# Layer 0's slots begin with the filling matmuls; input loads reordered, more staging buffers, three tail weights pre-rounded to 16 bits

**Trace summary.** The page is one execution under the profiler, slowest core; times in us unless marked ns, Lnnn a source line. Parts: engine busy times, 40 slices in busy tenths (PEclk is TensorE's granted clock), DMA queues, the critical chain, the costliest instruction groups (busy, mean ns, idle before and its releaser), DMA issues.

```text
span 2132.0 us, 42990 instructions; the slowest of 8 cores (2081.6 to 2132.0 us)
## 1 busy us (share of the span) xinstructions
PE 1865.8 (88%) x14744; PEld 976.1 (46%) x14888; DVE 825.0 (39%) x1912; ACT 775.8 (36%) x1085; POOL 680.3 (32%) x1254
## 2 busy tenths in 40 slices
PE   3798888889787999999999988888565999999997
PEld 2455555555444444444444455444222444444443
DVE  3665554666536211121124435555344121111134
ACT  4555454555535212111123325666432212121132
POOL 4753443454403333323343011011011423333332
PEclk9899898999989999999999999999797999999999
DMA  9645564565536410303044444444658312103012
GB/s 233 111 85 104 106 98 73 108 116 115 110 89 103 95 40 1 79 1 79 1 62 72 89 95 78 85 89 93 118 64 68 60 40 40 40 11 69 1 70 99
DMA packets 214915, 164.72 MB, mean 77 GB/s; under 512 B 155536, under 2 KB 197680, under 8 KB 210224
## 3 DMA queue, kind: packets, MB, share of 16 engines
q0 software_dynamic: 11952, 75.90, 20.4%
q1 hardware_dynamic: 200448, 77.68, 19.1%
q10 hardware_dynamic: 2304, 8.39, 1.3%
HBM read 170.13 MB, written 32.01 MB: 95 GB/s over the span
## 4 chain that ended last, share of the span: by engine, by line
PE 69%; DMA 15%; issue 5%; DVE 5%; POOL 2%; SPq 2%; ACT 2%; DVEq 0%; POOLq 0%; ACTq 0%
PE ps L1377 22%; PE pf L1359 11%; PE po L1359 11%; DMA akv<-kv 5%; DMA B<-on 5%; PE pf L1219 5%; PE po L1293 4%; PE pf L1433 2%; PE ps L1256 2%; DMA A<-xn 2%; PE pf L1426 2%; PE pf L1227 2%; PE pf L1422 2%; PE ps L1470 2%; PE po L1504 1%
## 5 line engine op out<-in xcount | busy, mean ns | idle before, releaser
L980 DVE TENSOR_TENSOR h<-ps,h 128x1024 f32<-128x1024 f32 x136 | 166.6, 1225 | 730.9 <-PE ps L1377 730.9
L1122 ACT ACTIVATE pt<-ps 128x1024 bf16<-128x1024 f32 (+2 forms) x312 | 300.1, 964 | 273.5 <-PE ps L1256 200.7
L1141 ACT ACTIVATE rl<-po 128x512 f32<-128x512 f32 (+1 forms) x160 | 84.9, 532 | 490.5 <-PE po L1359 484.0
L1219 PE MATMUL pf<-wqkv,A 128*128 128x384 bf16 x1088 | 238.6, 340 | 2.6 <-DVE kv L878 2.2
L1293 PE MATMUL po<-vx,pt 128*128 128x129 bf16 x2176 | 180.5, 227 | 63.5 <-DVE oc L888 62.6
L735 POOL TENSOR_TENSOR h1a<-rl 128x512 bf16<-128x512 f32 (+1 forms) x160 | 148.3, 928 | 255.4 <-ACT rl L1141 253.5
L735 POOL TENSOR_TENSOR h1b<-rl 128x512 bf16<-128x512 f32 (+1 forms) x160 | 145.3, 913 | 255.1 <-ACT rl L1141 254.4
L1293 PEld LDWEIGHTS po<-vx,pt 128*128 128x128 bf16 x2176 | 152.8, 101 | 116.9 <-issue 85.5
L1188 ACT ACTIVATE pt<-ps 128x768 bf16<-128x768 f32 (+2 forms) x184 | 155.2, 866 | 112.6 <-DVE ps L1013 68.0
L1141 ACT ACTIVATE rl<-pf 128x512 f32<-128x512 f32 (+1 forms) x160 | 85.3, 533 | 153.4 <-PE pf L1359 137.3
L629 POOL TENSOR_TENSOR kv<-tc,ts 128x128 f32<-128x128 f32 x136 | 62.0, 456 | 247.7 <-DVE ts L873 230.4
(11 more groups left out here) (138 smaller groups left out, 2553.6 us busy)
## 6 DMA issues: line engine op xcount, KB each, us to landing
akv<-kv SPq DMA_DIRECT2D x136, 128.0 KB, 2.6
y<-ys SPq DMA_DIRECT2D x17, 512.0 KB, 2.6
cv<-cavx POOLq DMA_DIRECT2D x8, 1040.0 KB, 16.2
ck<-cakt POOLq DMA_DIRECT2D x8, 1024.0 KB, 10.3
w1a<-w_ff POOLq DMA_DIRECT2D x4, 2048.0 KB, 18.9
w2a<-w_ff POOLq DMA_DIRECT2D x4, 2048.0 KB, 13.7
w1b<-w_ff POOLq DMA_DIRECT2D x4, 2048.0 KB, 14.7
w2b<-w_ff POOLq DMA_DIRECT2D x4, 2048.0 KB, 13.3
```

The costliest lines, as they stand in the source:

```text
L980: e.tensor_tensor(h[:, t, :], PS[k % 2][:].rearrange("p a n -> p (a n)"), h[:, t, :], ALU.add).then_inc(*hadd_done[l].up())
L1122: e.activation(out=PT[g % 3][:, :, 0:n], in_=PS[g % 2][:, :, 0:n], func=AF.Exp, scale=0.125).then_inc(*exp_done.up())
L1141: e.activation(out=RL[fc % 2][:, 0:n], in_=ring4(k)[:, 0:n], func=AF.Relu).then_inc(*relu_done[l].up())
L1219: ins = e.matmul(PF[:, q % 2, 0:384], A[:, kc, t * 128:(t + 1) * 128], W[u % 2][:, kc, :], start=(kc == 0), stop=(kc == 7))
```

**Timings so far.**

| what | value |
|---|---|
| time, median of 3 runs | 2112.96 us (2112.26 to 2121.81) |
| the profiled execution | 2134.27 us, span 2132.0 us (core 2, the slowest) |
| spans of the eight cores | 2081.6 to 2132.0 us |
| mean granted clock, die 0 and die 1 | 0.965 and 0.964 |
| PE busy over the span | 1865.8 us (88%) |
| VectorE / ScalarE / GpSimd busy | 825.0 / 775.8 / 680.3 us |
| ScalarE's exponentials in layer 0 (312), mean of one | 964 ns |
| DMA | 164.72 MB, mean 77 GB/s |
| PE busy, 100 to 600 us (layer 0's slots) | 423.36 of 500 us, granted clock 0.88 to 0.98 |
| PE busy, 760 to 1080 us (first MLP) | 318.42 of 320 us, granted clock 1.00, DMA share 0.17 |
| PE busy, 1200 to 1640 us (layer 1's attention) | 334.97 of 440 us, granted clock 0.91 |

**Reference program.**

```python
# h: 17 tiles of 128 rows x 1024 on each core, fp32 residual stream
# layer 0
hn = rmsnorm(h, g_attn[0]); q, k, v = split(hn @ w_a_qkv[0], 3)
q, k = rope(q), rope(k)                      # k, v are outputs too, in fp32
p = softmax(q1 @ k1.T / 8) - lam * softmax(q2 @ k2.T / 8)   # 8 heads, block-causal
o = rmsnorm(p @ v, a_subln) * (1 - lam0)
h = h + o @ w_a_o[0]
h = h + square(relu(rmsnorm(h, g_mlp[0]) @ w_ff1[0])) @ w_ff2[0]   # d_ff 4096
# layer 1: one shared K/V (w_kv), 16 heads, own chunk and 8 before, learned bias
q = rmsnorm(h, g_attn[1]) @ w_b_q
h = h + band_attention(q, k_sh, v_sh, b_rel) @ w_b_o
h = h + square(relu(rmsnorm(h, g_mlp[1]) @ w_ff1[1])) @ w_ff2[1]
y = rmsnorm(h, g_final)
```

**Change tried.**

`fill0(g)` moves ahead of `scores(g + 2)` in layer 0's slots. Buffers: the first 11 projections have `KV` and `QK16` buffers of their own, later ones go round 5 of them as before; `ON` has 5 instead of 3. The loads of the identity matrix and of the first rows change place and queue, and a head's weights are loaded 7 items into the head before instead of at its first. The plans move: head 7's projections end 8 slots sooner, the output projection starts 2 slots later, layer 1's head 6 has its items 5 slots sooner, and 64 filling matmuls instead of 48 are held back behind the last slot in both layers. Three layer 1 weights are rounded to 16 bits into DRAM during the first MLP and loaded from there. In layer 1 VectorE takes a slot's projected values ahead of the bias. The diff, cut (the other uses of the rings change their indices alone):

```diff
-HELD = 48
+HELD = 64
...
-    pmark = spread(steps, need, {}, np_, 8 * LEAD0, cost, head_at[7] + 4)
+    pmark = spread(steps, need, {}, np_, 8 * LEAD0, cost, head_at[7] - 4)
...
-    for g in range(head_at[7] + 6, count):
+    for g in range(head_at[7] + 8, count):
...
+BUF = [q if q < 11 else q % 5 for q in range(136)]
+USES = [sum(1 for p in range(q) if BUF[p] == BUF[q]) for q in range(136)]
+LAST = [max([p for p in range(q) if BUF[p] == BUF[q]], default=-1) for q in range(136)]
+ALL_USES = [BUF.count(i) for i in range(11)]
...
-        soft = len(gs) - 3
+        soft = len(gs) - (3 if u < 6 else 8)
...
+    wo16_d = nc.dram_tensor("wo16_scr", [128, 8, D], BF16).ap()
+    w1a16_d = nc.dram_tensor("w1a16_scr", [128, 8, D], BF16).ap()
+    w2a16_d = nc.dram_tensor("w2a16_scr", [128, 8, D], BF16).ap()
...
-        KV = [at("kv%d" % i, (65536 + 1024 * i) if i < 4 else 53248, [128, 2, 128], F32) for i in range(5)]
-        QK16 = [at("qk16_%d" % i, 54272 + 512 * i, [128, 2, 128], BF16) for i in range(5)]
+        KV = [at("kv%d" % i, 53248 if i == 4 else 65536 + 1024 * i if i < 4 else B_AT + 25344 + 1536 * (i - 5), [128, 2, 128], F32) for i in range(11)]
+        QK16 = [at("qk16_%d" % i, 54272 + 512 * i if i < 5 else B_AT + 26368 + 1536 * (i - 5), [128, 2, 128], BF16) for i in range(11)]
-        ON = [at("on%d" % i, 57344 + 5280 + 512 * i, [128, 2, 128], BF16) for i in range(3)]
+        ON = [at("on%d" % i, (62624, 63136, 63648, 56832, 64768)[i], [128, 2, 128], BF16) for i in range(5)]
...
-            e.dma_start(out=h[:, 0, :], in_=x_d[0:128, :]).then_inc(*x_in[0].up())
...
-                        for i in range(5):
-                            e.wait_ge(kv_out[i].sem, kv_out[i].at((135 - i) // 5 + 1))
-                        for i in range(5):
-                            e.wait_ge(qk_in[i].sem, qk_in[i].at((135 - i) // 5 + 1))
+                        for i in range(11):
+                            e.wait_ge(kv_out[i].sem, kv_out[i].at(ALL_USES[i]))
+                            e.wait_ge(qk_in[i].sem, qk_in[i].at(ALL_USES[i]))
-                        e.dma_start(out=h[:, 13, :], in_=x_d[13 * 128:14 * 128, :]).then_inc(*x_in[13].up())
-                    for i in range(3):
-                        e.wait_ge(o_in[i].sem, o_in[i].at((71 - i) // 3 + 1))
-                    for t in (14, 15):
+                    for i in range(5):
+                        e.wait_ge(o_in[i].sem, o_in[i].at((71 - i) // 5 + 1))
+                    for t in (13, 14, 15):
...
-                if q >= 5:
-                    e.wait_ge(kv_out[q % 5].sem, kv_out[q % 5].at(q // 5))
-                    e.wait_ge(qk_in[q % 5].sem, qk_in[q % 5].at(q // 5))
-                e.tensor_tensor(KV[q % 5][:, 0, :], TC[q % 2][:, 128:256], TS[q % 2][:, 128:256], ALU.add).then_inc(*ksum_done.up())
-                e.tensor_tensor(QK16[q % 5][:, 0, :], TC[q % 2][:, 0:128], TS[q % 2][:, 0:128], ALU.add)
+                if q >= 11:
+                    e.wait_ge(kv_out[BUF[q]].sem, kv_out[BUF[q]].at(USES[q]))
+                    e.wait_ge(qk_in[BUF[q]].sem, qk_in[BUF[q]].at(USES[q]))
+                e.tensor_tensor(KV[BUF[q]][:, 0, :], TC[q % 2][:, 128:256], TS[q % 2][:, 128:256], ALU.add).then_inc(*ksum_done.up())
+                e.tensor_tensor(QK16[BUF[q]][:, 0, :], TC[q % 2][:, 0:128], TS[q % 2][:, 0:128], ALU.add)
-                e.tensor_copy(QK16[q % 5][:, 1, :], KV[q % 5][:, 0, :]).then_inc(*rot_done.up())
+                e.tensor_copy(QK16[BUF[q]][:, 1, :], KV[BUF[q]][:, 0, :]).then_inc(*rot_done.up())
...
                 e.wait_ge(end_step.sem, end_step.at(3 * n + 3))
                 e.tensor_tensor(s8[:, 2:2 + m], s8[:, 2:2 + m], half[:, 0:m], ALU.pow).then_inc(*brs_done.up())
 
+            e.dma_start(out=ident[:], in_=ident_d).then_inc(*ident_in.up())
             load_w(0)
-            e.dma_start(out=ident[:], in_=ident_d).then_inc(*ident_in.up())
             e.memset(half[:], -0.5).then_inc(*half_done.up())
             for i in range(2):
...
                 for k in L0["norms"][g]:
                     rescale(NT + k)
                 for q in L0["out_items"][g]:
-                    if q < 136 and q % NT == 0 and 1 <= q // NT and q // NT + 1 < 8:
+                    if q < 136 and q % NT == 7 and 1 <= q // NT and q // NT + 1 < 8:
                         load_w(q // NT + 1)
                     if q == 10:
                         load_w(1)
...
                             rescale((2 if l == 0 else 4) * NT + t)
+                    if l == 0 and fg < 3 and bi == 4:
+                        dst, src = ((wo16_d, wbo_d), (w1a16_d, wff1_d[1, 0]), (w2a16_d, wff2_d[1, 0]))[fg]
+                        e.dma_start(out=dst, in_=src).then_inc(*w16_out[fg].up())
                     if l == 0 and fg == 3 and bi == 0:
 
...
-                        e.dma_start(out=Wo[1][:], in_=wbo_d).then_inc(*wo_in[1].up())
+                        e.wait_ge(w16_out[0].sem, w16_out[0].at(1))
+                        e.dma_start(out=Wo[1][:], in_=wo16_d).then_inc(*wo_in[1].up())
...
-                    e.dma_start(out=W1[1][0][:], in_=wff1_d[1, 0]).then_inc(*w1_in[0].up())
+                    e.wait_ge(w16_out[1].sem, w16_out[1].at(1))
+                    e.dma_start(out=W1[1][0][:], in_=w1a16_d).then_inc(*w1_in[0].up())
-                    e.dma_start(out=W2[1][0][:], in_=wff2_d[1, 0]).then_inc(*w2_in[0].up())
+                    e.wait_ge(w16_out[2].sem, w16_out[2].at(1))
+                    e.dma_start(out=W2[1][0][:], in_=w2a16_d).then_inc(*w2_in[0].up())
...
                 b = L0["blocks"][n]
                 of, s8 = OF[n % 2], S8[n % 3]
                 e.wait_ge(brs_done.sem, brs_done.at(n + 1))
-                if n >= 3:
-                    e.wait_ge(o_in[n % 3].sem, o_in[n % 3].at(n // 3))
+                if n >= 5:
+                    e.wait_ge(o_in[n % 5].sem, o_in[n % 5].at(n // 5))
                 for i in range(2 if b["j"] < 8 else 1):
-                    ins = e.scalar_tensor_tensor(ON[n % 3][:, i, :], of[:, i, 0:128], s8[:, 2 + i:3 + i], gsubr[:], ALU.mult, ALU.mult)
+                    ins = e.scalar_tensor_tensor(ON[n % 5][:, i, :], of[:, i, 0:128], s8[:, 2 + i:3 + i], gsubr[:], ALU.mult, ALU.mult)
                 ins.then_inc(*on_done.up())
 
             def add_rows(l, q, pos_item):
...
             e.wait_ge(ones1_done.sem, ones1_done.at(2))
-            bias_corners(0)
-            bias_corners(1)
             for g in range(-LEAD1, L1["end"]):
                 for n in L1["done"][g - 1]:
                     end_block(n)
-                if g < 0:
-                    if g == -1:
-                        bias(0)
-                        bias(1)
-                elif g + 2 < L1["count"]:
-                    bias(g + 2)
                 for q in L1["out_items"][g]:
                     kind, a, b = L1["items"][q]
                     if kind == "V":
                         values_out(q, a, b)
                     elif kind == "O":
                         add_rows(1, q, q - L1["first_o"])
+                if g < 0:
+                    if g == -2:
+                        bias_corners(0)
+                        bias_corners(1)
+                    if g == -1:
+                        bias(0)
+                        bias(1)
+                elif g + 2 < L1["count"]:
+                    bias(g + 2)
                 if g - 5 in L1["head_at"][1:7]:
                     bias_corners(L1["head_at"].index(g - 5) + 1)
...
 
-            for t in range(1, 8):
+            for t in range(5):
                 load_x(t)
             first_squares(0)
+            load_x(5)
+            load_x(6)
             first_squares(1)
+            load_x(7)
+            load_x(8)
+            first_squares(2)
             for t in range(NT):
-                if 8 + 2 * t < NT:
-                    load_x(8 + 2 * t)
                 if 9 + 2 * t < NT:
                     load_x(9 + 2 * t)
-                if t + 2 < NT:
-                    first_squares(t + 2)
+                if 10 + 2 * t < NT:
+                    load_x(10 + 2 * t)
+                if t + 3 < NT:
+                    first_squares(t + 3)
                 first_rows_out(t)
                 if t == 13:
...
             scores(0)
             scores(1)
             for g in range(L0["end"]):
+                fill0(g)
                 if g + 2 < L0["count"]:
                     scores(g + 2)
-                fill0(g)
                 if g < L0["count"]:
                     values(g)
 
```

More of the change, by code:

```diff
@@ L416, in build_nc @@
         ksum_done = sig("ksum_done")
-        qk_in = [dsig("qk_in%d" % i) for i in range(5)]
-        kv_out = [dsig("kv_out%d" % i) for i in range(5)]
+        qk_in = [dsig("qk_in%d" % i) for i in range(11)]
+        kv_out = [dsig("kv_out%d" % i) for i in range(11)]
         ck_in, cv_in = dsig("ck_in"), dsig("cv_in")
@@ L421, in build_nc @@
```

(19 more changed lines are left out.)

**Forecast.** TensorE was taken to bound both MLPs, unchanged, and to idle at the start and in both attention stages. Terms 8 + 4 + 30 + 16 + 12 + 10 = 80 us, three quarters taken: 60 us off 2113, 2053 us, range 2022 to 2085.

**After the run.** The kernel now needs 4.1% less time.

| | before | after |
|---|---|---|
| time, median | 2117.39 us (2112.26 to 2124.1, 4 runs) | 2031.53 us (2030.56 to 2033.53, 4 runs) |
| ratio | | 0.9594, 95% interval 0.956 to 0.9628 |
| the profiled execution, its span | 2134.27, 2132.0 us (core 2) | 2033.53, 2031.0 us (core 7) |
| spans of the eight cores | 2081.6 to 2132.0 us | 2012.3 to 2031.0 us |
| PE busy | 1865.8 us (88%) | 1860.4 us (92%) |

The kernel became 85.9 us faster; 2053 us was forecast.

The account below looks back on a forecast made before the run.

Parts of the forecast that it names:

- Layer 1's Wo and added rows: Layer 1's attention: the 15.6 us wait for Wo goes, the 39.6 us for added rows shrinks with smaller reads: 12 and 10 us.
- Layer 0's slots: Layer 0's attention slots: of TensorE's 62.6 us wait for a block's sums, 30 us go.
- The larger ring of output buffers: Layer 0's slots: five ON buffers help where VectorE stands at a full ring during a turning DMA; part of 30 us.
- Filling matmuls first: Layer 0's slots: scores and values then cover VectorE's products when a projection finishes just before the values; part of 30 us.
- The rival: All 312 slots: later scores delay exponentials, 0.3 us each, 94 us less 60 us gained, 2147 us; chance of slower 0.03.
- The end of layer 0: End of layer 0's slots: 13.5 us wait for Wo goes, held matmuls cover some of 12.0 us for turned blocks: 16 us.
- The start: Before layer 0's slots: 8 us of the identity's 21.6 us wait, and 4 us for eleven projections no longer awaiting stores.
- Three quarters of the sum: Whole kernel: 60 us taken of 80 us, as removed waits partly return elsewhere and another core may be slowest.
- no clock: Both attention stages: the clock, below full there, was counted as nothing.

**Why the prediction was right, and where it was wrong.**

The forecast was faster, 2053 us in a range of 2022 to 2085 us; measured were 2031.5 us against 2117.4 us. The direction and the stages were right. The gain was 85.9 us where 60 us was forecast, and several terms were mis-sized, one was missing, and one reason was wrong. Stages and waits below are means over the eight cores.

**The main cause.** More than half of the gain, 39.8 of 74.5 us as the mean of the cores, came from layer 1's attention, where the forecast had 22 us; 27.5 us came from layer 0's slots and 7.5 us from the start. Two parts carry layer 1's gain. With VectorE's order in layer 1 put back alone (bias ahead of the projected values) the stage took 23.0 us longer and the kernel 2059.4 us; with the fp32 loads of the three late weights put back alone the stage took 16.8 us longer and the kernel 2053.4 us. Together that is 39.8 us, the whole of the stage's gain; that they add up so well is partly chance, since untouched stages repeat within 3 us, and since a third part, the plan by which head 6's projections end sooner, was never put back alone. With 48 instead of 64 matmuls held back in layer 1 the kernel took 2032.3 us: nothing.

**The missing term.** The prediction's sum had no term at all for VectorE's order in layer 1 (projected values ahead of the bias), though the trace of before had 14.9 us of TensorE waiting for the copy of the values on the forecast's core (14.1 us as a mean):
```profile
PE pf L1426 <- DVE v L1040: 14.9, 16, 5.3
```
This was its largest error, for the old order costs 23.0 us of the stage. It also cost 7.0 us in the wait for added rows, which the wait for the copy did not show.

**Layer 1's Wo and added rows, 12 and 10 us.** The forecast let the wait for the output weights (Wo) go by the plan, and the wait for added rows shrink as VectorE stands behind shorter turning DMAs. The wait for Wo went, by 12.0 us as a mean, but a wait of 7.9 us for the turned block took part of its place. The wait for added rows fell by 18.4 us, and of that 4.1 us returned with fp32 loads and 7.0 us with VectorE's old order; the other 7.3 us were not traced. Wo was not waited for in any kernel that undid a part of the change, the one with fp32 loads included, so that the plan removed this wait is argued and not shown. That smaller reads speed the turning DMAs was right: the turn ahead of the first output projection took 24.87 us beside fp32 loads and 12.33 us beside 16-bit ones. But where it paid most was that turn (11.0 us of wait as a mean), not the added rows.

**Layer 0's slots, 30 us.** The wait for a block's sums fell by 20.9 us, from 53.9 to 33.0 us. The forecast gave two reasons. The larger ring of output buffers (five `ON` instead of three) was the right one: with three the wait was 46.9 us and the stage 9.5 us longer. Filling matmuls first was the wrong one: it was to hide VectorE's products behind scores and values, but with the scores first again the wait stayed at 34.3 us. That order, first in the change's title, was worth 4.5 us of the stage and about 4 us of the kernel (2035.5 us), through fewer waits for exponentials (1.6 against 4.3 us) and a little less busy time. The rival, by which later scores would delay ScalarE's exponentials by 94 us, thus had the wrong sign.

**The end of layer 0, 16 us.** The step "head 7's projections end eight slots sooner, so the wait for Wo goes, and the held matmuls cover some of the wait for turned blocks" failed as put. The wait for Wo went (11.0 us), but TensorE then met the first turned block, 16.7 us against 11.3 us, and added rows, 10.9 us against 1.1 us: the waits at this end rose from 23.4 to 27.6 us. Where the output projection begins TensorE stood idle for 16.4 us before and 17.0 us after; where the last block is turned, 7.1 and 10.5 us. With layer 0's plan of before put back in the changed kernel its stage took 9.5 us longer and the kernel 2044.0 us, so the plan did pay, 9.5 of the 16 us, but 4.0 us of that in the wait for a block's sums and none in the gap that the forecast named (17.4 us with the old plan, 17.0 us with the new). The wait of about 10 us for added rows stayed in every kernel that kept the changed loads (10.2 to 13.9 us). The chain shows why: the rows of tiles 13, 14 and 15 are fetched once the last block is turned, and before only 14 and 15 were. The larger output ring asks for this, as its fourth buffer (byte 56832) lies in the room of tile 13's rows (bytes 53248 to 57344 of the same count), so the ring's 9.5 us do not count what it costs here. No kernel with tile 13's load put back was run, so that reading is from the trace and the code alone; by the trace of one core about 5 of these 10 us are for the turn in either case.

**The start, 12 us.** The forecast counted 8 us for the identity and 4 us for the first eleven projections, which no longer wait for stores. It gave 7.5 us together. The wait for the identity, 21.0 us, went, and the waits for the first normed rows rose from 23.5 to 38.3 us in its place. The first tile's load alone took 17.27 us in the changed kernel's chain. No row shows the 4 us: TensorE's wait for VectorE to empty a projection's bank, 0.9 us before, was 3.5 us after. No kernel undid this part.

**Three quarters of the sum, and no clock.** The forecast's terms add up to 80 us, and it took 60 us of them because waits return elsewhere. They did return (14.8 us for the first rows, 7.7 us for layer 1's turned block, 4.2 us at the end of layer 0), so that part was right. The start gave 7.5 us and the waits that the other terms name fell by 39.4 us (20.9 - 4.2 + 4.3 + 18.4), of which 7.0 us belong to VectorE's order: 40 us for 80 us of terms. That the forecast of 60 us lies as near to the measured gain as it does is therefore partly luck, as what had no term made up the rest and more. Besides VectorE's order these are TensorE's busy time, 13.1 us less in the two attention stages, and the slowest core, some 11 us closer to the mean. The granted clock, counted as nothing, rose by 0.012 and 0.015; in proportion to it the 520.7 us of busy time in layer 0's stage would shrink by about 7 of the measured 11.0 us, an estimate.

**What stays open.** Layer 0's stage gained 27.5 us; the slot order, the ring of output buffers and the plan, each taken back alone, are 4.5, 9.5 and 9.5 us. The rest, 4 us, lies with the moved weight loads, the eleven projection buffers or an interplay of parts, and was not taken apart. Nor were the start and, in layer 1, head 6's plan.

**What to carry to other kernels.**

When TensorE issues scores behind the filling matmuls, the engine that drains the filling banks must take them in that order too: an in-order queue that first waits for the later product holds back a bank that is already full. Read every wait row as a term, the many short ones too: 16 waits of 14.9 us in sum stood for 23.0 us of the stage, while the single wait of 15.6 us for Wo was half replaced by the next one, 8.4 us for a turned block (both on the slowest core). A wait for a load that is removed at a stage's end is only worth what the next releaser leaves: list what TensorE would meet next before it is counted.

**What the runs showed of the hardware.**

Rounding three weights into DRAM while TensorE was bound by matmuls cost no time there (first MLP 532.8 us with the copies and 532.8 us without), and in the changed kernel a 2048 KB load from the rounded copy landed in 9.7 to 14.2 us where the one from fp32 took 14.4 to 26.7 us. Small turning DMAs issued by SyncE, 2.3 to 3.4 us in the median, took 10 to 25 us beside such loads issued by GpSimd. The granted clock in the two attention stages rose with fewer idle gaps (0.943 to 0.955, and 0.923 to 0.938), and stayed at 1.00 in the first MLP of both kernels.
